# Attention scores of a hybrid encoder layer from float32 operands or from stacked high and low float32r parts

**Profile.** The page is one execution under the profiler, slowest core; times in us unless marked ns, Lnnn a source line. Parts: engine busy times, 40 slices in busy tenths (PEclk is TensorE's granted clock), DMA queues, the critical chain, the costliest instruction groups (busy, mean ns, idle before and its releaser), DMA issues. The chain is left out here.

```text
span 2883.1 us, 46365 instructions
## 1 busy us (share of the span) xinstructions
PE 2610.6 (91%) x17205; PEld 2317.2 (80%) x17205; DVE 1432.8 (50%) x2635; ACT 1097.9 (38%) x2050; POOL 338.5 (12%) x414
## 2 busy tenths in 40 slices
PE   7999999928899959989799919999999999999997
PEld 6887799927777738877588819999999999999997
DVE  6536600036666632225555476555555555555553
ACT  6533211115555531123333304444444444444442
POOL 2000000013333300010022120100000101000100
PEclk9999999959999979999899959999999999999999
DMA  5212111157666523210012235666666666666662
GB/s 168 84 63 71 59 53 61 45 144 202 163 146 166 130 99 117 87 59 1 9 66 83 85 102 192 210 209 209 209 209 208 209 208 207 207 207 207 207 205 73
DMA packets 295172, 392.11 MB, mean 136 GB/s; under 512 B 24144, under 2 KB 236112, under 8 KB 294992
## 3 DMA queue, kind: packets, MB, share of 16 engines
q1 hardware_dynamic: 285776, 355.96, 39.1%
q0 software_dynamic: 9216, 33.56, 4.6%
HBM read 324.19 MB, written 65.27 MB: 135 GB/s over the span
## 5 line engine op out<-in xcount | busy, mean ns | idle before, releaser
L2219 PE MATMUL moe_pg<-moe_xh,moe_guh 128*128 128x256 f32 x2048 | 581.8, 284 | 7.0 <-DVE moe_xl L2307 7.0
L2219 PE MATMUL moe_pg<-moe_xh,moe_gul 128*128 128x256 f32 x2048 | 579.5, 283 | 0.0
L2219 PE MATMUL moe_pg<-moe_xl,moe_guh 128*128 128x256 f32 x2048 | 579.4, 283 | 0.0
L2219 PEld LDWEIGHTS moe_pg<-moe_xh,moe_guh 128*128 128x128 f32 x2048 | 392.5, 192 | 16.7 <-issue 12.3
L2219 PEld LDWEIGHTS moe_pg<-moe_xl,moe_guh 128*128 128x128 f32 x2048 | 392.7, 192 | 3.2
L2219 PEld LDWEIGHTS moe_pg<-moe_xh,moe_gul 128*128 128x128 f32 x2048 | 392.6, 192 | 0.0
L2296 DVE TENSOR_TENSOR moe_gul<-lists_gu,moe_guh 128x2048 fp32r<-128x2048 f32 x128 | 293.5, 2293 | 178.2 <-ACT moe_guh L2244 178.2
L2244 ACT ACTIVATE moe_guh<-lists_gu 128x2048 fp32r<-128x2048 f32 x128 | 243.1, 1899 | 57.6 <-PEq L2177 57.6
L2266 ACT ACTIVATE moe_gs<-moe_pg 128x256 f32<-128x256 f32 x128 | 49.1, 384 | 465.5 <-PE moe_pg L2219 465.4
L2206 PE MATMUL moe_py<-moe_wdh,moe_hh 128*128 128x512 f32 x512 | 205.1, 401 | 0.0
L2206 PE MATMUL moe_py<-moe_wdl,moe_hh 128*128 128x512 f32 x512 | 200.4, 391 | 0.0
(11 more groups left out here) (391 smaller groups left out, 5376.3 us busy)
## 6 DMA issues: line engine op xcount, KB each, us to landing
lists_gu<-in_w_exp_gate SPq DMA_DIRECT2D x64, 1024.0 KB, 5.2
lists_gu<-in_w_exp_up SPq DMA_DIRECT2D x64, 1024.0 KB, 7.7
lists_wd<-in_w_exp_down SPq DMA_DIRECT2D x64, 1024.0 KB, 4.8
proj_w<-in_w_in SPq DMA_DIRECT2D x11, 1024.0 KB, 6.2
scratch_wide<-proj_wide SPq DMA_DIRECT2D x64, 128.0 KB, 1.7
mix_qk<-scratch_qkT SPq DMA_DIRECT2D x16, 512.0 KB, 4.2
mix_nm<-scratch_negM SPq DMA_DIRECT2D x32, 256.0 KB, 6.3
mix_ei<-scratch_eiT SPq DMA_DIRECT2D x32, 256.0 KB, 6.9
```

Source lines behind the costliest of these rows:

```text
L2219: mm = pe.matmul(pg[f % 2][:, q, :], w[f % RING][:, q, c, :], x[b][:, c, :], start=(c == 0 and n == 0), stop=(c == KD - 1 and n == 2))
```

**Timings so far.**

| what | value |
|---|---|
| median of 3 executions | 2891.2 us (2887.55 to 2892.94) |
| profiled execution, its own time | 2884.76 us |
| its span | 2883.1 us |
| busy over the span: PE, DVE, ACT, POOL | 91%, 50%, 38%, 12% |
| first and last score matmul (L980) | 669.5 and 1006.4 us |
| 900 to 1000 us: PE, DVE, ACT, POOL busy | 92.84, 64.89, 56.43, 36.10 us |
| 900 to 1000 us: share of DMA engines busy | 0.60 |
| 900 to 1000 us: key loads of 192 KB, issue to landing | 6.9 us |
| 900 to 1000 us: query loads of 256 KB, issue to landing | 8.0 us |
| the first head of two tiles on DVE (L1175) | 951.48 and 972.89 us |

**Computes.**

```python
def windowed_sink_attention(q, k, v, sink):
    qb = q.reshape(B, NB, ATT_BLOCK, KV, G, Dh)          # blocks of 128 tokens
    kb, vb = band(k), band(v)                            # 3 blocks of keys for one of queries
    scores = jnp.einsum('bnqkgd,bnskd->bnkgqs', qb, kb).astype(jnp.float32) * (Dh ** -0.5)
    ...
    scores = jnp.where(valid[None, :, None, None], scores + bias[None, None], -jnp.inf)
    p = jnp.exp(scores - m)
    denom = jnp.sum(p, axis=-1, keepdims=True) + jnp.exp(sink_l - m)
    out = jnp.einsum('bnkgqs,bnskd->bnqkgd', (p / denom).astype(v.dtype), vb)

aq = rmsnorm(aq.reshape(B, S, ATT_HEADS, ATT_HEAD_DIM), q_g)
ak = rmsnorm(ak.reshape(B, S, ATT_KV_HEADS, ATT_HEAD_DIM), k_g)
att_out = windowed_sink_attention(aq, ak, av, sink)
```

**Modification.** The projection splits normed queries and keys into a rounded high part and a low part, and writes both to DRAM. In the mixer the high parts of a head's queries lie on partitions 0 to 63 and the low parts on 64 to 127; the high parts of the keys are loaded to both halves, the low parts to one. A score becomes two float32r passes, added in PSUM. All operands are loaded as float32 into one staging buffer, and GpSimd copies them into pairs of float32r tiles, before it makes the gate of the tile. The zeroing of the key tiles goes. Half of the weights of `memory_kv` is now loaded in that phase and not in the mixer, to make room.

```diff
+            def send_parts(high, low, n, col):
+                sp.wait_ge(m["flat_ready"], NFT + n + 1)
+                sp.dma_start(high[:, col:col + GT], root[n % 2][:]).then_inc(high_out[n % 2], 16)
+                sp.dma_start(low[:, col:col + GT], flat[n % 2][:, 0:GT]).then_inc(flat_out[n % 2], 16)
...
                         dve.scalar_tensor_tensor(out=flat[b][:, 0:GT], in0=raw[b][:], scalar=(gq if v < K0 else gk)[:, 0:1],
-                                                 in1=root[b][:], op0=ALU.mult, op1=ALU.mult).then_inc(m["flat_ready"], 1)
+                                                 in1=root[b][:], op0=ALU.mult, op1=ALU.mult).then_inc(m["normed"], 1)
+                        dve.wait_ge(m["normed"], n + 1)
+                        dve.tensor_copy(root[b][:].bitcast(F32R), flat[b][:, 0:GT]).then_inc(m["qk_high"], 1)
+                        dve.wait_ge(m["qk_high"], n + 1)
+                        dve.tensor_tensor(flat[b][:, 0:GT], flat[b][:, 0:GT], root[b][:], ALU.subtract).then_inc(m["flat_ready"], 1)
...
-        q, v = pair("q", [P, ATT_W // P, P]), pair("v", [P, BK, KV_W])
-        kk = pair("k", [P, 2, ATT_KV, W])
+        q_raw, kh_raw, kl_raw = p.sb("q_raw", [P, AH, P]), p.sb("kh_raw", [P, ATT_KV, W]), p.sb("kl_raw", [ATT_DIM, ATT_KV, W])
+        q, v = pair("q", [P, AH, P], F32R), pair("v", [P, BK, KV_W])
+        kh, kl = pair("kh", [P, ATT_KV, W], F32R), pair("kl", [ATT_DIM, ATT_KV, W], F32R)
...
             def load_att(n):
+                keys = slice((n - 1 + lo) * P, (n - 1 + hi) * P)
+                if n >= 1:
+                    sp.wait_ge(q_taken, n)
+                sp.dma_start(q_raw[0:ATT_DIM], aqh_v[:, :, n * P:(n + 1) * P]).then_inc(q_in, 16)
+                sp.dma_start(q_raw[ATT_DIM:P], aql_v[:, :, n * P:(n + 1) * P]).then_inc(q_in, 16)
+                for half in range(2):
+                    sp.dma_start(kh_raw[ATT_DIM * half:ATT_DIM * (half + 1), :, lo * P:hi * P], akh_v[:, :, keys]).then_inc(q_in, 16)
+                sp.dma_start(kl_raw[:, :, lo * P:hi * P], akl_v[:, :, keys]).then_inc(q_in, 16)
                 sp.wait_ge(headed, AH * n + AH)
-                sp.dma_start(q[b][:], aq_v[:, :, n * P:(n + 1) * P]).then_inc(q_in[b], 16)
-                for half in range(2):
-                    sp.dma_start(kk[b][64 * half:64 * half + 64, half, :, lo * P:hi * P],
-                                 ak_v[:, :, (n - 1 + lo) * P:(n - 1 + hi) * P]).then_inc(q_in[b], 16)
...
-            for b in range(2):
-                pool.memset(kk[b][:], 0.0).then_inc(zeroed, 1)
+            def take_queries(n):
+                b = n % 2
+                lo, hi = edges(n)
+                at = slice(lo * P, hi * P)
+                pool.wait_ge(q_in, 80 * (n + 1))
+                if n >= 2:
+                    pool.wait_ge(scored, AH * (n - 1))
+                pool.tensor_copy(q[b][:], q_raw[:])
+                pool.tensor_copy(kh[b][:, :, at], kh_raw[:, :, at])
+                pool.tensor_copy(kl[b][:, :, at], kl_raw[:, :, at]).then_inc(q_taken, 1)
...
             for n in range(TILES):
+                if n + 1 < TILES:
+                    take_queries(n + 1)
                 pool.wait_ge(gate_th, n + 1)
...
-                    pe.matmul(psc[h % 2][:, lo * P:hi * P], q[b][:, h // 2, :],
-                              kk[b][:, h % 2, h // (AH // ATT_KV), lo * P:hi * P], start=True, stop=True).then_inc(scored, 1)
+                    g = h // (AH // ATT_KV)
+                    pe.matmul(psc[h % 2][:, lo * P:hi * P], q[b][:, h, :], kh[b][:, g, lo * P:hi * P], start=True, stop=False)
+                    pe.matmul(psc[h % 2][:, lo * P:hi * P], q[b][0:ATT_DIM, h, :], kl[b][:, g, lo * P:hi * P],
+                              start=False, stop=True).then_inc(scored, 1)
...
-                pe.wait_ge(q_in[b], 64 * (n // 2) + 64)
+                pe.wait_ge(q_taken, n + 1)
+                pe.wait_ge(v_in[b], 16 * (n // 2) + 16)
...
+            sp.dma_start(*load_v).then_inc(wv_in, 16)
...
+            pe.wait_ge(wv_in, 16)
```

More of the change, by code:

```diff
@@ L184, in input_projection @@
         w_in, flat_out, wide_out = p.pair_of_sems("w_in"), p.pair_of_sems("flat_out"), p.pair_of_sems("wide_out")
+        high_out = p.pair_of_sems("high_out")
         names = ("high_ready", "low_ready", "q_done", "q_squared", "q_taken", "ssq_done", "root_ready",
-                 "inv_ready", "flat_done", "flat_ready", "wide_done", "wide_taken",
+                 "inv_ready", "normed", "qk_high", "flat_done", "flat_ready", "wide_done", "wide_taken",
                  "halo_put", "strip_ready", "c1_ready", "mid_ready", "y_ready", "half_set", "ssq_x", "ms_done", "rstd_done", "x_scaled", "x_turned", "xh_ready", "xl_ready")
@@ L214, in load_x @@
                     sp.dma_start(staged(i, j), x_v[i * GROUP + j]).then_inc(x_in[i % 2][j], 16)
-            def send_flat(dst, n, col):
-                sp.wait_ge(m["flat_ready"], n + 1)
-                sp.dma_start(dst[:, col:col + GT], flat[n % 2][:, 0:GT]).then_inc(flat_out[n % 2], 16)
+            def send_parts(high, low, n, col):
+                sp.wait_ge(m["flat_ready"], NFT + n + 1)
+                sp.dma_start(high[:, col:col + GT], root[n % 2][:]).then_inc(high_out[n % 2], 16)
+                sp.dma_start(low[:, col:col + GT], flat[n % 2][:, 0:GT]).then_inc(flat_out[n % 2], 16)
             def send_conv(f, n, i):
@@ L263, in _ @@
                         for i in range(GROUPS):
-                            send_flat(s["aqT"][2 * v + c] if u < K0 else s["akT"], NFT + (2 * v + c) * GROUPS + i, i * GT)
+                            high, low = (s["aqH"][2 * v + c], s["aqL"][2 * v + c]) if u < K0 else (s["akH"], s["akL"])
+                            send_parts(high, low, (2 * v + c) * GROUPS + i, i * GT)
                 if u == K0:
@@ L275, in _ @@
                 sp.wait_ge(wide_out[b], 16 + 16 * TILES // 2 * (1 + W_UNITS))
+                sp.wait_ge(high_out[b], 16 * (NQT // 2))
         @block.gpsimd
@@ L464, in _ @@
                         act.wait_ge(m["ssq_done"], n + 1)
+                        if n >= 2:
+                            act.wait_ge(high_out[b], n // 2 * 16)
                         act.activation(root[b][:], pss[b][:], ACT.Sqrt, bias=k["eps"][:], scale=1.0 / ATT_DIM).then_inc(m["root_ready"], 1)
@@ L731, in mixer @@
         sinkarg, sinkexp, den, rden = (p.sb(n, [P, AH]) for n in ("sinkarg", "sinkexp", "den", "rden"))
-        ob = pair("ob", [P, ATT_W])
         qk, va = pair("qk", [P, 2 * MH, P]), pair("va", [P, MH, HD])
@@ L743, in mixer @@
         th, gg, junk = (p.sb(n, [P, ML_W]) for n in ("th", "gg", "junk"))
+        ob = pair("ob", [P, ATT_W])
         parts = room[:].rearrange("p r (c n) -> p (r c) n", n=ML_W)
@@ L754, in mixer @@
         pU1 = [[pX[:, 0:2], pX[:, 2:4]], [halves(x) for x in pT]]
-        dist_made, bias_made, bias_masked, sink_in, sink_neg, zeroed = (
-            p.sem(n) for n in ("dist_made", "bias_made", "bias_masked", "sink_in", "sink_neg", "zeroed"))
-        q_in, out_sent = p.pair_of_sems("q_in"), p.pair_of_sems("out_sent")
+        dist_made, bias_made, bias_masked, sink_in, sink_neg = (
+            p.sem(n) for n in ("dist_made", "bias_made", "bias_masked", "sink_in", "sink_neg"))
+        q_in, q_taken, v_in, out_sent = p.sem("q_in"), p.sem("q_taken"), p.pair_of_sems("v_in"), p.pair_of_sems("out_sent")
         scored, maxed, exped, turned = (p.sem(n) for n in ("scored", "maxed", "exped", "turned"))
@@ L773, in mixer @@
         block = p.block()
-        aq_v = s["aqT"].rearrange("c p t -> p c t")
-        ak_v = s["akT"].rearrange("(g d) t -> d g t", g=ATT_KV)
+        aqh_v, aql_v = (s[n].rearrange("c (e d) t -> d (c e) t", e=2) for n in ("aqH", "aqL"))
+        akh_v, akl_v = (s[n].rearrange("(g d) t -> d g t", g=ATT_KV) for n in ("akH", "akL"))
         qk_v = s["qkT"].rearrange("f p t -> p f t")
@@ L820, in load_att @@
                 lo, hi = edges(n)
-                sp.wait_ge(headed, AH * n + AH)
-                sp.dma_start(q[b][:], aq_v[:, :, n * P:(n + 1) * P]).then_inc(q_in[b], 16)
-                for half in range(2):
-                    sp.dma_start(kk[b][64 * half:64 * half + 64, half, :, lo * P:hi * P],
-                                 ak_v[:, :, (n - 1 + lo) * P:(n - 1 + hi) * P]).then_inc(q_in[b], 16)
-                sp.dma_start(v[b][:, lo:hi, :], s["wide"].rearrange("t p n -> p t n")[:, n - 1 + lo:n - 1 + hi, 0:KV_W]).then_inc(q_in[b], 16)
+                keys = slice((n - 1 + lo) * P, (n - 1 + hi) * P)
[6 more added lines that the diff above has]
+                sp.dma_start(kl_raw[:, :, lo * P:hi * P], akl_v[:, :, keys]).then_inc(q_in, 16)
+                sp.wait_ge(headed, AH * n + AH)
+                sp.dma_start(v[b][:, lo:hi, :], s["wide"].rearrange("t p n -> p t n")[:, n - 1 + lo:n - 1 + hi, 0:KV_W]).then_inc(v_in[b], 16)
             sp.wait_ge(ones_set, DEEP + 2)
@@ L832, in _ @@
```

(26 more changed lines are left out.)

**Forecast.** TensorE was taken to bound the mixer's tiles; 34 us saved over 16 tiles, mostly given back on GpSimd, left 2 us in the last tile and 2 to 5 in the first: about 7 us less, 2884 us (2866 to 2906).

**After the run.** The kernel now needs 2.2% more time.

The changed kernel takes 2959.84 us (median of 4, 2957.38 to 2962.17) beside 2892.07 us for the kernel before: a ratio of 1.0224, 95% interval 1.0199 to 1.0248, or some 65 us more by the ratio (the two medians are 68 us apart). The forecast was 2884 us, in a range of 2866 to 2906 us.

| stage of the span | before, us | after, us | more |
|---|---|---|---|
| up to the first score (projection, gates, backward states) | 669.5 | 701.7 | 32.2 |
| first to last score (16 tiles) | 336.9 | 380.2 | 43.3 |
| last score to the end | 1876.7 | 1877.7 | 1.0 |

What follows compares the result with a forecast made beforehand.

Steps and rivals of the forecast that it cites:

- VectorE's two extra operations in the projection hide behind its matmuls: In the projection: the two operations added on VectorE were to be hidden behind the matmuls there, with no time given.
- Eight heads save about 2.6 us of TensorE a tile: Mixer scores: two passes at 0.5 to 0.55 us replace 0.86 us; 2.1 us on TensorE's path, 34 us over 16 tiles.
- the prediction's own rule: Mixer tiles: a stall lengthens one tile and eases the next's wait, so it is about half the 4.3 us lacking: 2.2 us.
- In the mixer's tiles TensorE sets the pace: Mixer tiles: TensorE, busy for 92.84 of 100 us, was taken to set the tile's 21.4 us.
- Most of this I expect to be given back on GpSimd: Mixer: operands land at 18.2 us, copies take 3.1 us, masks come late; a tile takes 21.5 us, as before.
- The weights moved to the next phase: 2 MB of weights leave the mixer's queue, hidden by some 30 us of other matmuls; first tiles gain 2 to 5 us.

**Why the prediction was wrong.**

The change made the kernel 2.24% slower (65 us), where 7 us less was forecast. The largest part, 30 us, was lost in the projection: a store held up by VectorE's added work held up the stores behind it, TensorE stood idle for 2.24 us and then ran at 1.2 GHz for about 60 us.

**"VectorE's two extra operations in the projection hide behind its matmuls": the step that failed, and the main cause.** The forecast put this term at nothing. By busy time they do hide, since TensorE works without a break while VectorE splits the keys. But the last pair of key stores waits for the split, and SyncE issues the stores of the next output only behind it. They came 4 us later (358.88 instead of 354.81 us), the two output buffers stayed full, and TensorE idled for 2.24 us. The 2.24 us were the small part: the granted clock then was 0.51 for 58 us, 1.2 GHz instead of 2.4, with 278 matmuls done in place of 507. With two of those stores issued ahead of the last key stores and nothing else changed, the first score came at 670.7 us instead of 701.7, and the ratio to the kernel before fell from 1.0224 to 1.0119: 30 us. Why the clock took about 60 us to come back is open. The Trainium skill, page "TensorE: Matmul & The Clock Gate", section "HAM oscillation — how this bites in real kernels", describes the pattern for waits on loads, 3 to 5 us each, with some 1.67 us of slow work behind each of them. The trace agrees in kind and not in size: its wait was for an output buffer and shorter (2.24 us), and the slow stretch was far longer, and here the measurement decides.

**"Eight heads save about 2.6 us of TensorE a tile", with two float32r passes for a float32 pair: wrong in sign.** The forecast took the recorded durations of matmuls, 0.86 us for the float32 pair and 401 ns for a float32r matmul of 512 columns. Such durations overlap: in the kernel before, float32r matmuls of 512 columns are recorded at 0.39 us each and start 0.23 us apart (1199.90 and 1200.13 us, L1389). From start to start the float32 pair holds TensorE for 0.64 us, and the two passes hold it for 0.72 us. In 0.18 us of this no weight load runs: the load of the 64-row pass starts only that long after the load before it has ended. With a second pass of 128 rows (its scores are another sum) that gap is gone: the pair took 0.42 to 0.44 us in 65 of the 69 places where nothing behind it waited. The Trainium skill says on the same page, section "The mechanism", in its list of what overlaps, that a weight load overlaps matmuls in flight only where its row group (the strip of the array's rows that it uses) differs, though it also lets a load go ahead into a background weight buffer. The list's form does not hold here: the load of a 128-row pass started 0.09 us after a 128-row matmul had started, and that of the 64-row pass 0.34 us after. By the prediction's own rule, that a tile gives way by half of what the masks are late, a tile without the gain would have come to 22.5 us instead of 21.5, an estimate of about 16 us more over the tiles. Together with the 8 us that the passes cost in the end, that is less than the 30 us of the stores.

**"In the mixer's tiles TensorE sets the pace": not borne out.** It was busy for 92.84 of 100 us. But in the changed kernel without GpSimd's copies a second pass of 128 rows took 30 us of TensorE's busy time out of the stretch of scores, and the median was 2944.95 us with it and without it: TensorE's waits for the exponentials rose from 25.8 to 51.6 us. ScalarE and VectorE wait for TensorE in turn, and a busy share of 93% is made of the recorded durations, which overstate the time that a matmul holds the engine. So in that kernel a cheaper pair brought nothing. Its granted clock was lower too (0.92 instead of 0.94), and whether the saving went to the waits alone or to the clock as well stays open.

**"Most of this I expect to be given back on GpSimd": right in kind, and wrong in size.** The operands were to land late and GpSimd's copies, with the gate, the scaling and the masks behind them, to hold up the next tile. The low keys landed 21.2 us after the first score in the tile shown and 20.6 us in the median (forecast 18.2), the copies took 2.6 us (3.1), and VectorE waited 1.52 us for the mask in the tile shown (2.2), in 8 tiles and 14.2 us in all. With the gain of the passes missing, this was no compensation but a loss: with the copies moved behind the masks the ratio is 1.0180, without copies 1.0165, which is 13 and 17 us less than with the change as it was.

**The weights moved to the next phase: hidden there, as forecast.** From the last score to the end the kernel took 1877.7 us instead of 1876.7.

**The clock in the tiles was not in the sum at all.** From the first to the last score the mean granted clock fell from 0.99 to 0.91, so some 69 us were at 1.2 GHz instead of 7. Without copies it was 0.94, so a part of their 17 us may be the clock's. With the stores ahead, no copies and float32 scores it was still 0.95, or some 35 us at 1.2 GHz. The 28 us more than before cost TensorE at most 14 us of work, an estimate from the two levels, and that would cover the 9 us that are left. No run changed the clock alone, so this is not shown.

In sum, of some 65 us the held-up stores with their clock account for 30 and GpSimd's copies for 17, and both undone together give 48. The float32r passes account for about 8 (a float32 matmul in their place, with the product of the low keys left out: 1.0030 instead of 1.0057; the intervals overlap a little). Some 9 us stay open: they are there with float32 scores and without copies. With the stores ahead and without copies (1.0057), leaving out the 448 KB of low parts a tile did not help (1.0082), and making ScalarE's decays later did not either (1.0057). The layout of the loads on 64 partitions and the other memory plan were not tried by themselves.

**What to carry to other kernels.**

When work is added ahead of a store, follow the issuing queue past that store: what stands behind it, which buffer it frees, and who waits for the buffer; then put the idle time of TensorE down with the slow stretch that may follow, which here made the loss 13 times the wait. Price matmuls by their distance from start to start in a timeline, not by their durations, and look at the weight load between them. A busy share of 93% does not show that an engine sets the pace; take some of its work away in one run and see whether the time moves.

**What the runs showed of the hardware.**

- An idle time of 2.24 us on an otherwise busy TensorE was followed by about 60 us at 1.2 GHz, though TensorE was busy throughout; one of 1.26 us, 14 us earlier in the same kernel, was followed by none. In the kernel before, waits of 2.47 and 2.63 us in the mixer were each followed by only 3.4 us at the lower level. What makes the return slow is open.
- The weight load of a 64-row pass (183 ns in the median, 192 ns for 128 rows) was not taken ahead as that of a 128-row pass was: no weight load ran for 0.18 us before it, nor for 0.19 us ahead of the 128-row load that came next. With 128 rows throughout, both gaps went. The load times are within 9 ns of each other, which nearly agrees with the Trainium skill, page "TensorE: Matmul & The Clock Gate", section "LDWEIGHTS (loading the stationary operand)", by which the number of rows does not matter.
- A pair of float32 instructions for 384 columns took 0.64 us from start to start, and two float32r passes of the same 384 columns and 128 rows took 0.44 us: the gain of float32r over float32 at this size is 0.20 us where both passes are needed.
